# Experts at 96 rows in place of 64 or 128, and the output projection taken block by block

**Profiler page.** One profiled execution on the slowest core, in us unless ns is written; L12 is line 12 of the kernel. 1 busy time (PEld: TensorE's weight loads), 2 busy tenths in 40 slices (PEclk: granted clock), 3 DMA queues, 4 the chain that ended last, 5 costly groups with the idle time before them and its releaser, 6 DMA issues.

```text
span 2131.5 us, 15997 instructions
## 1 busy us (share of the span) xinstructions
PE 1918.6 (90%) x6498; PEld 957.3 (45%) x6498; DVE 527.4 (25%) x1229; ACT 281.9 (13%) x623; POOL 24.0 (1%) x27
## 2 busy tenths in 40 slices
PE   5999797888999999997978788999969999699997
PEld 2445354534444544454555553443324533244543
DVE  3126465433232531003155530000110011000011
ACT  2111132111000000002212210011000101000100
POOL 0000100000000000000000000000000000000000
PEclk9999798799999999999995889999979999899999
DMA  9211440217656875312210159699998899997850
GB/s 356 77 60 40 160 156 1 74 58 259 220 173 194 282 249 181 119 59 80 69 69 1 40 195 346 232 355 390 390 393 305 300 377 394 388 391 246 320 178 30
DMA packets 227083, 437.40 MB, mean 205 GB/s; under 512 B 9640, under 2 KB 79656, under 8 KB 226856
## 3 DMA queue, kind: packets, MB, share of 16 engines
q1 hardware_dynamic: 226984, 435.99, 57.3%
HBM read 434.92 MB, written 1.05 MB: 205 GB/s over the span
## 4 chain that ended last, share of the span: by engine, by line
PE 81%; DVE 5%; issue 4%; DMA 4%; SPq 4%; ACT 1%; POOL 1%; POOLq 0%; DVEq 0%
PE bank L897 14%; PE bank L958 14%; PE bank L487 8%; PE bank L971 7%; PE bank L923 7%; PE bank L893 6%; PE bank L593 3%; SPq L1148 3%; PE bank L920 2%; PE bank L702 2%; PE bank L605 2%; DMA mem<-in_w_ada 2%; PE bank L723 2%; DMA mem<-in_moe_w_down 1%; PE bank L951 1%
## 5 line engine op out<-in xcount | busy, mean ns | idle before, releaser
L897 PE MATMUL bank<-mem,X 128*128 128x512 f32 (+1 forms) x768 | 312.4, 565 | 28.3 <-issue 28.3
L958 PE MATMUL bank<-mem 128*128 128x512 f32 (+1 forms) x768 | 312.6, 560 | 7.9 <-DMA mem<-in_ffn_w_down 7.9
L897 PEld LDWEIGHTS bank<-mem,X 128*128 128x128 f32 x768 | 146.5, 193 | 182.4 <-issue 179.3
L1223 ACT ACTIVATE mem<-bank 128x256 f32<-128x256 f32 (+3 forms) x260 | 116.0, 456 | 798.4 <-PE bank L958 324.2
L487 PE MATMUL bank<-mem 128*128 128x512 f32 (+1 forms) x512 | 207.0, 562 | 6.8 <-ACT mem L1223 6.0
L958 PEld LDWEIGHTS bank<-mem 128*128 128x128 f32 x768 | 144.1, 191 | 153.5 <-issue 150.3
L1464 DVE TENSOR_TENSOR GATE<-GATE,bank 128x256 f32<-128x256 f32 (+2 forms) x48 | 25.0, 521 | 630.1 <-ACT GATE L1223 630.1
L893 PE MATMUL bank<-mem,X 128*64 128x512 f32 (+1 forms) x768 | 161.7, 573 | 12.1 <-issue 9.2
L971 PE MATMUL bank<-mem 128*128 128x512 f32 x352 | 158.9, 592 | 0.0
L487 PEld LDWEIGHTS bank<-mem 128*128 128x128 f32 x512 | 97.9, 194 | 109.1 <-issue 98.5
L923 PE MATMUL bank<-mem,GATE 128*128 128x512 f32 x320 | 140.6, 592 | 0.0
(11 more groups left out here) (198 smaller groups left out, 1418.9 us busy)
## 6 DMA issues: line engine op xcount, KB each, us to landing
mem<-in_moe_w_gate SPq DMA_DIRECT2D x80, 1024.0 KB, 11.7
mem<-in_moe_w_up SPq DMA_DIRECT2D x80, 1024.0 KB, 14.0
mem<-in_moe_w_down SPq DMA_DIRECT2D x40, 2048.0 KB, 13.8
mem<-in_w_ada SPq DMA_DIRECT2D x12, 2048.0 KB, 8.3
mem<-in_w_ada SPq DMA_DIRECT2D x24, 1024.0 KB, 5.2
mem<-in_ffn_w_gate SPq DMA_DIRECT2D x20, 1024.0 KB, 5.5
mem<-in_ffn_w_up SPq DMA_DIRECT2D x20, 1024.0 KB, 8.1
mem<-in_ffn_w_down SPq DMA_DIRECT2D x20, 1024.0 KB, 10.0
```

The costliest lines, as they stand in the source:

```text
L897: last = mm(bank[2 + w][:, 0:n], xe[:, k, :], gu[:, k, w, 0:n], start=k == 0, stop=k == KD - 1)
L958: last = mm(bank[4 + b][:, 0:2 * u], ht[:, k, (b0 + b) * P:(b0 + b) * P + P], gu[:, k, :, 0:u], k == 0, k == KD - 1)
L1223: return nc.scalar.activation(o, i, func, **kw)
```

**Timings so far.**

| | before |
|---|---|
| median of three runs | 2139.34 us |
| profiled execution, its own time | 2133.38 us |
| its span in the trace | 2131.5 us |
| TensorE busy (matmul) | 1918.6 us, 90% of the span |
| VectorE, ScalarE busy | 527.4 us, 281.9 us |
| mean granted TensorE clock | 0.934 of full speed |
| read from HBM | 434.92 MB, 205 GB/s over the span |

**Task.**

```python
def swiglu(t, wg, wu, wd):
    return (jax.nn.silu(t @ wg) * (t @ wu)) @ wd
...
    logits = (t @ router).astype(F32)
    top_v, top_i = lax.top_k(logits, MOE_TOP_K)
    top_w = jax.nn.softmax(top_v, axis=-1)
    combine = jnp.sum(jax.nn.one_hot(top_i, N_EXPERTS, dtype=F32) * top_w[..., None], axis=1).astype(h.dtype)
    out = jnp.zeros_like(t)
    for e in range(N_EXPERTS):
        out = out + combine[:, e:e + 1] * swiglu(t, wg[e], wu[e], wd[e])
...
        hx = rms_norm(x, norm1[i]) * (1 + mod[:, 1]) + mod[:, 0]
        mix_x, mix_c = hybrid_mixer(hx, hc, rope_cos, rope_sin, lp, not last)
        x = x + mod[:, 2] * mix_x
        x = x + mod[:, 5] * channel_mixer(rms_norm(x, norm2[i]) * (1 + mod[:, 4]) + mod[:, 3], i, ...)
```

**Modification.** Every expert is run at 96 rows without a branch: 64 rows as before, and 32 more in four column tiles of 32, of which each takes a quarter of the output columns. Rows beyond 96 go to up to five second turns at 128 rows, all behind one flag. In the mixer the output projection goes by token blocks, and normalization, transposes and filter work for the next layer stand between its products. The late modulation products stand between those of the input projection, with a third weight slot. The first two loads of the dense layer are issued earlier.

```diff
-TURNS = 2 * 2 * SEQ // 2 // (P + 1)
-assert FFN % P == 0 and MSTEPS % MSLOTS == 0 and TURNS == 3
+ROWS = 96
+TURNS = 2 * SEQ // (ROWS + 1)
+assert FFN % P == 0 and MSTEPS % MSLOTS == 0 and TURNS == 5
 NEG = -1.0e30
...
-        def sizes(eng, e):
-
-            return (eng.value_load(table[0:1, 2 * e:2 * e + 1], min_val=0, max_val=1),
-                    eng.value_load(table[0:1, 2 * e + 1:2 * e + 2], min_val=0, max_val=1))
+        def any_turn(eng):
+
+            at = 2 * TURNS
+            return eng.value_load(table[0:1, at:at + 1], min_val=0, max_val=1)
 
...
         def experts(eng, job):
 
-            now = sizes(eng, 0)
             for e in range(NE):
-                then = sizes(eng, e + 1) if e + 1 < NE else None
                 if e == NE - 1:
-                    again = second_turns(eng)
-                with eng.If(now[0]):
-                    job(e, True)
-                with eng.If(now[1]):
-                    job(e, False)
-                now = then
+                    eng.wait_ge(again_ready, 1)
+                    again = any_turn(eng)
+                job(e, ROWS)
             return again
 
...
+                    ada_products(0, LATE_TILES[0])
                     ssd_outputs(layer, 1)
                     ssd_scores(layer, 2)
                     w = tile(384)
                     hy_product(layer, w, 3)
+                    g_last = len(tile_done)
+                    tile_done.append(None)
+                    ada_products(0, LATE_TILES[1])
+                    ada_sums()
                     ssd_outputs(layer, 2)
                     ssd_scores(layer, 3)
                     hy_product(layer, w, 4)
+                    ada_products(0, LATE_TILES[2])
+                    ada_sums()
                     ssd_outputs(layer, 3)
                     hy_product(layer, w, 5)
-                    tile_ends(S)
-                    late_modulation()
+                    tile_done[g_last] = (S.full, S.n)
+                    ada_products(0, LATE_TILES[3])
+                    ada_sums()
+                    ada_sums()
...
             def output(layer):
+                turned, n = {}, [0]
+
+                def turn_y(b):
+                    to_features(y_v, [b])
+                    turned[b] = S.n, V.n
+
+                def product(w, b):
+                    pe.wait_ge(a_free, turned[b][0])
+                    pe.wait_ge(v_free, turned[b][1])
+                    o = V.open()
+                    V.close(over_k(o[:, :], lambda k: ht[:, k, b * P:b * P + P], lambda k: w[:, k, :]))
+                    if b == blocks_out(layer)[-1]:
+                        tile_ends(V)
+                    if layer + 1 < DEPTH and n[0] in STAGE_AFTER_PRODUCT:
+                        filter_stage(layer + 1, STAGE_AFTER_PRODUCT[n[0]])
+                    n[0] += 1
+
                 c.hear(y_ready)
-                to_features(y_v, blocks_out(layer))
-                S.drained()
-                V.drained()
-                for half in range(2):
-                    w = tile(512)
-                    for b in blocks_out(layer):
-                        o = V.open()
-                        V.close(over_k(o[:, :], lambda k: ht[:, k, b * P:b * P + P], lambda k: w[:, k, :]))
-                        if b == blocks_out(layer)[-1]:
-                            tile_ends(V)
-                        n = half * NB + b
-                        if layer + 1 < DEPTH and n in STAGE_AFTER_PRODUCT:
-                            filter_stage(layer + 1, STAGE_AFTER_PRODUCT[n])
+                turn_y(0)
+                turn_y(1)
+                w0 = tile(512)
+                product(w0, 0)
+                if layer + 1 < DEPTH:
+                    turn_y(2)
+                product(w0, 1)
+                w1 = tile(512)
+                product(w1, 0)
+                if layer + 1 < DEPTH:
+                    turn_y(3)
+                product(w1, 1)
+                if layer + 1 < DEPTH:
+                    product(w0, 2)
+                    product(w1, 2)
+                    to_features(xn, [0], xn_ready)
+                    product(w0, 3)
+                    to_features(xn, [1], xn_ready)
+                    product(w1, 3)
+                    to_features(xn, [2, 3], xn_ready)
+                else:
+                    to_features(xn, [0, 1], xn_ready)
 
...
-                        if few:
+                        if rows < P:
+                            o = bank[2 + s % 2] if rows == 64 else bank[2]
                             for h in range(2):
-                                last = mm(bank[2 + s % 2][64 * h:64 * h + 64, 0:n], xe[:, k, 0:64],
+                                last = mm(o[64 * h:64 * h + 64, 0:n], xe[:, k, 0:64],
                                           gu[:, k, :, n // 2 * h:n // 2 * h + n // 2], start=k == 0, stop=k == KD - 1)
-                        else:
+                        if rows == ROWS:
+                            for q in range(n // P):
+                                last = mm(bank[3][32 * q:32 * q + 32, 0:2 * P], xe[:, k, 64:ROWS],
+                                          gu[:, k, :, P * q:P * q + P], start=k == 0, stop=k == KD - 1)
+                        if rows == P:
                             for w in range(2):
                                 last = mm(bank[2 + w][:, 0:n], xe[:, k, :], gu[:, k, w, 0:n],
                                           start=k == 0, stop=k == KD - 1)
...
-                    n = MWIDTH[s] // 2 if few else MWIDTH[s]
+                    n = MWIDTH[s] // 2 if rows < P else MWIDTH[s]
                     for f in range(n // P):
                         last = nc.tensor.transpose(bank[4][:, f * P:f * P + P], mav[:, f * P:f * P + P], ident)
+                    if rows == ROWS:
+                        m = 32 * (MWIDTH[s] // P)
+                        last = nc.tensor.transpose(bank[4][:, n:n + m], mav[0:m, n:n + P], ident[0:m, 0:m])
                     last.then_inc(t_full, 1)
 
                 def down(s):
...
                     for f in range(tiles_of):
-                        h, own = f // (tiles_of // 2), f % (tiles_of // 2)
+                        begin, end = s == 0 and f == 0, s == MSTEPS - 1 and f == tiles_of - 1
+                        at64 = P * (f % (tiles_of // 2)) + 64 * (f // (tiles_of // 2))
                         for half in range(2):
                             w = mdn[i][:, f, half * 512:half * 512 + 512]
-                            begin, end = s == 0 and f == 0, s == MSTEPS - 1 and f == tiles_of - 1
-                            if few:
-                                last = mm(bank[half][64 * half:64 * half + 64, :], mat[s][:, own, 64 * h:64 * h + 64], w,
+                            if rows < P:
+                                last = mm(bank[half][64 * half:64 * half + 64, :], mat[s][:, at64:at64 + 64], w,
                                           start=begin, stop=end)
                             else:
-                                last = mm(bank[half][:, :], mat[s][:, f, :], w, start=begin, stop=end)
+                                last = mm(bank[half][:, :], mat[s][:, f * P:f * P + P], w, start=begin, stop=end)
+                        if rows == ROWS:
+                            at32 = MWIDTH[s] // 2 + 32 * f
+                            for q in range(4):
+                                last = mm(bank[1 - q // 2][32 * q:32 * q + 32, 0:256], mat[s][:, at32:at32 + 32],
+                                          mdn[i][:, f, 256 * q:256 * q + 256], start=begin, stop=end)
                     last.then_inc(down_used, 1)
 
...
-                    pe.wait_ge(table_ready, 1)
-                    again = experts(pe, lambda e, few: expert_job(e, e > 0, e < NE - 1, few))
+                    more = experts(pe, lambda e, rows: expert_job(e, e > 0, e < NE - 1, rows))
                     put_back(NE - 1)
-                    for i in range(TURNS):
-                        with pe.If(again[i]):
-                            gather(NE + i)
-                            expert_job(NE + i, False, False, False)
-                            put_back(NE + i)
+                    with pe.If(more):
+                        again = second_turns(pe)
+                        for i in range(TURNS):
+                            with pe.If(again[i]):
+                                gather(NE + i)
+                                expert_job(NE + i, False, False, P)
+                                put_back(NE + i)
 
...
+                        ffn_loads(0, range(1), *ffn)
+                        sp.wait_ge(x_ready, NB)
+                        ffn_loads(0, range(1, 2), *ffn)
                         half_load(0)
                         half_load(1)
+                        gate_biases(layer + 1)
 
...
+                    normalize(layer, [0])
+                    add_product(0, 2)
+                    normalize(layer, [1])
+                    add_product(1, 2)
+                    features(layer, [0], 2)
```

(225 more changed lines are left out.)

107 lines of the change are left out of this document (39 added, 68 removed).

**After the run.** Change in run time: +4.0%.

The changed kernel took 2224.44 us (median of four runs, 2221.72 to 2231.37) against 2140.49 us of the kernel before: ratio 1.0396, 95% interval 1.0378 to 1.0414. It is 84 us slower; 52 us faster were forecast.

The account below looks back on a forecast made before the run. TensorE was taken to set the pace in the experts. From 2139 us, 18 us saved in the experts and 34 us in the mixer gave 2087 us, range 2045 to 2140.

Parts of the forecast that it names:

- What bounds the experts: Eight experts: TensorE sets the pace; at an even 100 us per expert the weight bytes need only 348 GB/s.
- The table wait, the branch stalls and the waits for weights: Experts: the 6.4 us size-table wait, 128-row branch stalls and weight waits between successive 64-row experts were all to go.
- The price of the 32-row part: Each expert: 66 units at 0.46 us make 30.5 us; with 67 and 4.5 us, 102 us per expert.
- unmeasured term: Experts: switch between 64-wide and 32-wide tiles, 132 times each; at 0.14 us an expert costs about 116 us, slower.
- The mixer: Ends of the mixer: shorter waits and gaps in layers 0 and 1 save together 34 us.
- The gap between the output projection and the dense layer: From 468.2 to 489.95 us: some 15 of 22 us go, as normalization and the first weights come ahead.
- The 9.5 us of waits for the late modulation's weights: Layer 0, late modulation: it waited 9.5 us for its weights; most of this was to go.
- The layer-1 estimate: Mixer, layer 1: gaps like those in layer 0 may give 10 us, an estimate.
- the strongest way to the other side: Experts: one has over 96 rows, so a 128-row turn of about 125 us follows alone; time 2212 us.

**Why the prediction was wrong.**

**The main cause: changes of tile width on TensorE.** The changed kernel took 2224.4 us against 2140.5 (ratio 1.0396), since the eight 96-row experts took 934 us, 117.1 us each once under way, where four at 64 rows and four at 128 had taken 834 us with all their waits. An expert changes its tile width 140 times, nearly always between 64 and 32 columns, at 0.14 us each: 20 us. With the same products in another order, all of the wide part of a step and then all of the narrow part (24 changes), an expert took 100.5 us and the kernel 2090.2 us, 2.25% faster than before; with 76 changes an expert took 108.0 us and the kernel 2151.8 us. The products are the same in all three and only their order differs; from 140 to 76 changes it is 9.15 us for 64, or 0.143 us each, and from 76 to 24 it is 7.49 us for 52, or 0.144. Neither the length of the products nor the bank explains it: where both widths have 256 columns the price is the same, and products that alternate between banks in one width pay nothing. The Trainium skill, TensorEngine Tiling (Array Packing), section Key Properties, has a mechanism: "Changing tiling mode (not just tile) drains the TensorE." The trace agrees that a change costs something, 0.14 us at the full granted clock; that a drain is what fills these 0.14 us it doesn't show.

**What bounds the experts: right.** The forecast said that TensorE sets the pace, and that at an even 100 us per expert the weights need no more than 348 GB/s. With 100.5 us per expert the trace shows 352 GB/s and TensorE busy throughout. The table wait, the branch stalls and the waits for weights did go. With the two parts kept apart the eight experts took 801 us, 33 less than before, where 18 less had been forecast.

**The price of the 32-row part: the step that failed.** It was put at 0.46 us for eight records, a quarter of a row that had 16 records of twice the columns in 1.85 us, and 4.5 us of an expert were added, as an estimate, for changes and transposes; 102 us were forecast for an expert. The overlap of four tiles was right: 0.43 us for eight records. But the 1.85 us were 1.71 us of columns (four times 0.427) and 0.14 us of one change of width. A fixed cost was thus scaled down with the length of the block, and then met 140 times in an expert. The mis-sized term is the change, taken at about 0.03 us (4.5 us over 132 of them; there are 140), measured at 0.14: 20 us of an expert in place of 4.5, which is the 15 us by which it came out above 102. The forecast named this as its unmeasured term, with a value of 0.14 us giving about 116 us for an expert and a slower kernel; that was the case that came, and it was given too small a weight. By the forecast's own figures this case makes 8 times 116 = 928 us of experts and, less the 34 us in the mixer, a kernel of 2199 us; yet the range ended at 2140. A first size of the term could have been read before the run: in the trace of before a 64-row block of 32 records behind full-width work took 7.02 us, and the 16 records that followed it in the same width took 3.43. Twice 3.43 is 6.86, so the change into the width cost 0.16 us.

**The mixer: most of the gain missed.** The forecast had 34 us there; with the old experts in the changed mixer the kernel took 2124.9 us against 2138.3, a gain of 13.4 us, and in the traces 3.5 us of it lie behind the experts, where second turns now stand behind one flag. The gap between the output projection and the dense layer shrank by 14.5 us (21.7 to 7.2), as forecast (15), and the stretch from the first transpose for that projection to the dense layer by 13.3. The 9.5 us of waits for the late modulation's weights went, but gained nothing: from the first projection to the attention it took 205.5 us in place of 200.5. VectorE's work on queries and keys, with a 6.8 us root on GpSimd, had run beside those transfers and now came behind the modulation results. With it put ahead again this stretch took 196.4 us, and the kernel 2211.7 in place of 2224.4 (2.7 us of that were there before the stretch began). So the forecast counted a wait of TensorE as lost time where another chain was using it. The layer-1 estimate (10 us) came out near 6: from the first projection of layer 1 to the first gather it was 286.0 us before and 280.2 after. Against the gain stand 6.0 us at the very start: the first projections began at 54.5 us in place of 48.5, with a mean granted clock of 0.81 against 0.93 until then. The products and their order are the same there. From 30 to 40 us the granted clock was 0.50 (the lower level, 1.2 GHz) against 0.85, and one group of eight records took 7.19 us in place of 3.95; ahead of it TensorE had been idle for 7.1 us, waiting for weights, against 5.6. The five variants of the changed kernel began at 51.5 to 54.6 us; why the start comes out so differently is open. In the traces these parts nearly add up: 6.0 and 5.0 us lost, 13.3 and 5.8 gained, 8.1 in sum, where the experts begin 7.5 us earlier.

**One expert over 96 rows, the strongest way to the other side: not taken.** No expert had over 96 rows, and no second turn ran.

**What to carry to other kernels.**

When products of two tile widths share TensorE, keep each width together as long as buffers allow: a change cost 0.14 us here, as much as a third of eight narrow records, and the same products took 117.1 or 100.5 us by their order alone. Before scaling a measured block to a shorter one, split its time into a part per column and a part per block, by two blocks of different length. And before a wait is booked as a gain, look at what the other engines do during it.

**What the runs showed of the hardware.**

Column tiles of 32 overlap fourfold in f32, at 256 columns too: 64 records of 0.39 us each passed in 3.59 us, 0.056 us apart. The Trainium skill, TensorE: Matmul & The Clock Gate, section Measured speedup vs the span model, has a measured speedup of 2.38 for three column tiles of 32 at 512 columns. No run here has three: in four tiles 16 records of 512 columns took 1.85 us, and at full width 6.88 us, 3.7 times as long. Not expected was that a change between 64-wide and 32-wide tiles costs the same in either direction: 0.15 us into the wide tiles and 0.14 us into the narrow ones. The root on GpSimd took 6.77 us for 128 by 40 values and 1.01 us for 128 by 4, so one instruction on 40 columns there lasts nearly as long as the 7.02 us of a whole 64-row step of gate and up products.
